# Block products in a dense feed-forward, and the place of a decay chain in a projection

### What is the reference?

```python
def token_mixers(hc, hl, w_in, w_out, sink, w2_f, b_f, w2_b, b_b, gla_g, conv_w, cos, sin, ctx_out):
    ...
    proj = jnp.concatenate([hc, hl], axis=1) @ w_in          # (512, 1024) @ (1024, IN_W)
    (a_q, a_k, a_v, l_q, l_k, l_v, l_gf, l_gb, l_af, l_ab, s_b, s_c, s_x) = jnp.split(proj, offs, axis=-1)
    ...
    la_f = (jax.nn.log_sigmoid((l_af @ w2_f + b_f).astype(F32)) / GLA_TAU).reshape(B, T, GLA_HEADS, GLA_DK)
    la_b = (jax.nn.log_sigmoid((l_ab @ w2_b + b_b).astype(F32)) / GLA_TAU).reshape(B, T, GLA_HEADS, GLA_DK)
    ...
    # chunked linear attention in both directions: cumulative sums of la_f, la_b, their exponentials
    # on keys and queries, chunk states and outputs; windowed attention; short gated convolution

def swiglu(t, w_gu, w_down):                                  # dense: t (512, 1024), D_FF 2816
    g, u = jnp.split(t @ w_gu, 2, axis=-1)
    return (jax.nn.silu(g) * u) @ w_down

def reference(...):
    ...
    for l in range(2):
        # adaLN-modulated RMSNorm -> token_mixers -> gated residual -> adaLN-modulated RMSNorm
        if l % 2 == 0:
            f = swiglu(h2, ffn_w_gu[l // 2], ffn_w_down[l // 2])      # h2: 256 context + 256 latent tokens
        else:
            f = moe_swiglu(h2, router_w[l // 2], expert_w_gu[l // 2], expert_w_down[l // 2])   # top 2 of 8
        # gated residual; in the last layer the latent tokens alone
    return rmsnorm(xl, final_norm_g)
```

### What was edited?

Two things are changed. First, in the dense feed-forward the gate and up tiles of the same 128 hidden columns are taken as a 2x2 block product (two weight matrices, two halves of the contraction, two halves of the tokens) and formed by the seven-product scheme with shared sums. Two of the 22 tiles keep the plain form. GpSimd makes four sums of weight blocks per tile, each of the seven 128x512 weight operands is split by ScalarE and VectorE into one of eight places, and TensorE makes seven products of 4 contraction steps, 3 matmuls each, 256 columns wide. VectorE combines the seven results. The sums of activations are made once. Second, in the second layer's projection the decay logits of both directions are multiplied after the third unit, and the first direction's chain and the second direction's log sigmoid are made during the projection, in other buffers. The load of one group of modulation weights is also moved behind the last gate and up tile, since its buffer now holds activation sums.

```diff
+        fsum = sb("fsum", [P, 2, FJ, T], F32, part)
+        part.close()
         fhi = sb("fhi", [P, FJ, T], F32R, region)
         flo = sb("flo", [P, FJ, T], F32R, region)
         sg = sb("sg", [P, 2, T], F32, region)
-        lraw = sb("lraw", [P, LU, UNIT], F32, region)
+        part = ExitStack()
+        lraw = sb("lraw", [P, LU, UNIT], F32, part)
+        part.close()
+        tm = sb("tm", [P, 19, CTX], F32R, region)
...
+        back_state = state[:, 1, 1:NCH + 1, :].rearrange("p (g c) n -> p g (c n)", g=GT)
+        gt1 = [[gtf[:, 0, :, :], gtt[:, 0, :, :]], [gtf[:, 0, :, :], back_state]]
+        gt2 = [[gtf[:, 1, :, :], gtt[:, 1, :, :]], [gtf[:, 1, :, :], gate[:, 0:2, :]]]
+
+        def wide(x, a):
+            return fsum[:, x, a:a + 2, :].rearrange("p a (b n) -> p (a b) n", n=CTX)
+
+        x12, x22, t3 = wide(1, 9), wide(1, 7), wide(1, 5)
+        t1, t2, t4 = wide(0, 9), wide(0, 7), wide(0, 5)
+        B11, B12, B21, B22 = [(slice(4 * a, 4 * a + 4), slice(CTX * b, CTX * b + CTX)) for a in range(2) for b in range(2)]
+        whf = whi[:, :, :].rearrange("p h n -> p (h n)")
+        wlf = wlo[:, :, :].rearrange("p h n -> p (h n)")
 
...
+        J0, JN, G0 = (2, 0), (FJ - 2, FJ), (0, FJ - 2)
+        PARTS = 7
+        S2, S1, S3, S4 = sq[:, 0, :], sq[:, 1, :], xn[:, 0, :], xn[:, 1, :]
+        S_OF = {1: (S2, 2), 3: (S3, 3), 4: (S1, 1), 6: (S4, 4)}
+        V0 = V_FFN[0]
+
+        def place7(i, p):
+            return (p + (6 + min(max(p // PARTS - 2, 0), 4) if i else 0)) % 8
+
...
+        def part_source(i, p):
+            n, x = p // PARTS, p % PARTS
+            if x in S_OF:
+                return S_OF[x][0]
+            return landed_in(unit_of(i, n, x == 5))[0][:, 0:512] if x == 0 else \
+                landed_in(unit_of(i, n, x == 5))[0][:, 512:1024]
+
...
+        def part_hi_of(act, i, p):
+            n, x = p // PARTS, p % PARTS
+            kind, q = before_part(i, p)
+            if kind == "part":
+                counted(act, part_done, split_used, i, q)
+            else:
+                act.wait_ge(split_used, i * BLOCK + V0 + q + 1)
+            if x in S_OF:
+                act.wait_ge(wsum_ready, 4 * (G0[i] + n) + S_OF[x][1])
+            else:
+                unit_landed(act, i, unit_of(i, n, x == 5))
+            q = place7(i, p)
+            count_one(nc.scalar.activation(whf[:, 512 * q:512 * q + 512], part_source(i, p), ACT.Copy),
+                      part_hi, hi_ready, p)
+
+        def part_lo_of(dve, i, p):
+            counted(dve, part_hi, hi_ready, i, p)
+            q = place7(i, p)
+            count_one(nc.vector.tensor_tensor(wlf[:, 512 * q:512 * q + 512], part_source(i, p),
+                                              whf[:, 512 * q:512 * q + 512].bitcast(F32), ALU.subtract),
+                      part_lo, lo_ready, p)
+
...
+        def decay_steps(l):
+
+            return (2, 4, 5) if l else (PROJ - 3, PROJ - 2, PROJ - 1)
 
...
+                        if l == 1 and m == 0:
+                            pe.wait_ge(abs_done, 2 * GT * l + 2 * GT)
+                            pe.wait_ge(z_out, l + 1)
...
+                    if l == 1 and n == 2:
+                        pe.wait_ge(fm_out[l], 1)
+                        logits_z(l)
...
+            def part_product(i, p):
+                n, x = p // PARTS, p % PARTS
+                g = G0[i] + n
+                counted(pe, part_lo, lo_ready, i, p)
+                if g == 0:
+                    if x in (0, 2):
+                        pe.wait_ge(fh_ready[0], {0: 1, 2: 2}[x])
+                    if x in (1, 3, 4, 5):
+                        pe.wait_ge(tlo_ready, {1: 1, 3: 2, 4: 3, 5: 5}[x])
+                elif x == 0:
+                    pe.wait_ge(first_out, g)
+                elif x in (1, 3, 4, 6):
+                    pe.wait_ge(comb_out, 5 * (g - 1) + {1: 1, 3: 2, 4: 4, 6: 5}[x])
+                if i and n == 0 and x == 3:
+                    pe.wait_ge(down_out[0], i * KT + 1)
+                xh, xl = [(lambda k: hhi[:, k, 0:CTX], lambda k: hlo[:, k, 0:CTX]),
+                          (lambda k: tm[:, k, :], lambda k: tm[:, 4 + k, :]),
+                          (lambda k: hhi[:, 4 + k, 0:CTX], lambda k: hlo[:, 4 + k, 0:CTX]),
+                          (lambda k: tm[:, 8 + k, :], lambda k: tm[:, 12 + k, :]),
+                          (lambda k: hhi[:, k, CTX:T], lambda k: hlo[:, k, CTX:T]),
+                          (lambda k: mr4[:, k, :], lambda k: tm[:, 16 + k, :] if k < 2 else rs2[:, k - 2, :]),
+                          (lambda k: hhi[:, 4 + k, CTX:T], lambda k: hlo[:, 4 + k, CTX:T])][x]
+                bank = (0, 2, 1, 5, 4, 3, 6)[x]
+                for k in range(4):
+                    c = 512 * place7(i, p) + P * k
+                    mm = three(ps[:, bank, 0:CTX], whf[:, c:c + P], wlf[:, c:c + P], xh(k), xl(k),
+                               k == 0, k == 3)
+                count_one(mm, part_done, split_used, p)
 
             def ffn(l, v0, blocks):
                 c0 = q_col(l)
                 xh, xl = lambda k: hhi[:, k, c0:T], lambda k: hlo[:, k, c0:T]
                 for i in range(blocks):
-                    for j in range(FJ):
-                        for part in range(2):
-                            r = 2 * j + part
+                    for j in range(J0[i]):
+                        for half in range(2):
+                            r = 2 * j + half
                             v = v0 + r
-                            pe.wait_ge(lo_ready, i * BLOCK + (v + 1))
-                            if part == 0 and j >= 2:
-                                pe.wait_ge(fh_ready[l], i * FJ + (j - 1))
+                            pe.wait_ge(lo_ready, v + 1)
                             if r >= 2:
-                                fm_tile(v, ps[:, 2 * part + j % 2, c0:T], xh, xl, KT).then_inc(split_used, 1)
+                                fm_tile(v, ps[:, 2 * half + j % 2, c0:T], xh, xl, KT).then_inc(split_used, 1)
                             elif r == 1:
                                 two_tiles(v0, ps[:, 0, c0:T], ps[:, 2, c0:T], xh, xl, normed(2 * l + 1))
-                            if i * BLOCK + r in TURN_AT:
-                                mod_turns(TURN_AT[i * BLOCK + r])
+                            if r in TURN_AT:
+                                mod_turns(TURN_AT[r])
+                    for p in range(PARTS * JN[i]):
+                        part_product(i, p)
+                    pe.wait_ge(comb_out, 5 * (G0[i] + JN[i] - 1) + 4)
...
                     hi(v + H)
-                    if kind == "fm" and f == AQ + 1:
+                    at = decay_steps(l)
+                    if n == at[0]:
                         logits_abs(l, 0)
+                        if l == 1:
+                            logits_abs(l, 1)
                         softplus(l, 0)
-                    if kind == "fm" and f == AQ + 2:
+                        if l == 1:
+                            softplus(l, 1)
+                    if n == at[1]:
                         key_exp(l, 0)
-                    if kind == "fm" and f == AQ + 3:
+                    if n == at[2]:
                         ref_exps(l, 0)
+                        if l == 1:
+                            nc.scalar.preload_act_table_set("silu_and_others")
 
 
...
+            def gate_silu(l, i, n):
+                act.wait_ge(comb_out, 5 * (G0[i] + n) + 5)
+                j = J0[i] + n
+                nc.scalar.activation(sg[:, j % 2, :], sg[:, j % 2, :], ACT.Silu).then_inc(sg_ready[l], 1)
+
...
+            def weight_sum(i, n, m):
+                g = G0[i] + n
+                a1, a2 = (landed_in(unit_of(i, n, up))[0] for up in range(2))
+                out, in0, in1, op, x = [(S1, a2[:, 0:512], a2[:, 512:1024], ALU.add, 4),
+                                        (S2, S1, a1[:, 0:512], ALU.subtract, 1),
+                                        (S3, a1[:, 0:512], a2[:, 0:512], ALU.subtract, 3),
+                                        (S4, a1[:, 512:1024], S2, ALU.subtract, 6)][m]
+                if m < 2:
+                    unit_landed(pool, i, unit_of(i, n, 1 - m))
+                if g:
+                    counted(pool, part_lo, lo_ready, *((i, PARTS * (n - 1) + x) if n else (0, PARTS * (JN[0] - 1) + x)))
+                if m in (1, 3):
+                    pool.wait_ge(wsum_ready, 4 * g + m // 2 + 1)
+                nc.gpsimd.tensor_tensor(out, in0, in1, op).then_inc(wsum_ready, 1)
+
+            def up_lo(l, i, j):
+                pool.wait_ge(fhi_ready[l], i * FJ + (j + 1))
+                nc.gpsimd.tensor_tensor(flo[:, j, :], hf[:, j % 2, :], fhi[:, j, :].bitcast(F32),
+                                        ALU.subtract).then_inc(flo_ready[l], 1)
+
             def ffn(l, blocks):
-                c0 = q_col(l)
+                pool.wait_ge(hlo_done, 2 * KT)
+                for out, (ks, cs) in ((x12, B12), (x22, B22)):
```

(152 more changed lines are left out.)

259 lines of the change are left out of this document (167 added, 92 removed).

### What did one profiled run look like?

The page is one execution under the profiler, slowest core; times in us unless marked ns, Lnnn a source line. Parts: engine busy times, 40 slices in busy tenths (PEclk is TensorE's granted clock), DMA queues, the critical chain, the costliest instruction groups (busy, mean ns, idle before and its releaser), DMA issues.

```text
span 1383.1 us, 19620 instructions
## 1 busy us (share of the span) xinstructions
PE 1283.0 (93%) x7072; PEld 1012.5 (73%) x7072; DVE 812.3 (59%) x1185; ACT 685.8 (50%) x977; POOL 116.6 (8%) x86
## 2 busy tenths in 40 slices
PE   5999976899999999999999976788999999999997
PEld 1788743458688888888877964476888888888876
DVE  2322687753532332322335377666988988988896
ACT  5423352642622211322325344355877877887784
POOL 2200000003011100111120000011000000000070
PEclk9999988899999999999999997899999999999999
DMA  9432255256123321323312443627999999999995
GB/s 360 147 109 90 92 198 184 99 180 255 61 92 101 131 73 61 107 91 123 106 53 85 141 133 137 244 105 285 402 354 375 387 369 351 403 371 354 393 381 209
DMA packets 96847, 283.30 MB, mean 205 GB/s; under 512 B 8704, under 2 KB 10256, under 8 KB 96528
## 3 DMA queue, kind: packets, MB, share of 16 engines
q1 hardware_dynamic: 90880, 264.27, 53.2%
q0 software_dynamic: 3600, 12.58, 2.4%
q10 hardware_dynamic: 2304, 5.58, 1.0%
HBM read 270.86 MB, written 11.53 MB: 204 GB/s over the span
## 4 chain that ended last, share of the span: by engine, by line
PE 81%; DVE 8%; ACT 5%; DMA 3%; issue 2%; SPq 0%; ACTq 0%; DVEq 0%
PE ps L746 13%; PE ps L748 13%; PE ps L747 13%; PE ps L1177 6%; PE ps L1178 6%; PE ps L1179 6%; PE ps L1194 3%; PE ps L1196 3%; PE ps L1192 3%; PE ps L723 2%; DMA raw<-in_w_mod 2%; PE ps L840 2%; PE ps L839 2%; PE ps L841 2%; PE ps L1009 1%
## 5 line engine op out<-in xcount | busy, mean ns | idle before, releaser
L627 DVE TENSOR_TENSOR wlo<-raw,whi 128x1024 fp32r<-128x1024 f32 (+2 forms) x271 | 351.1, 1311 | 262.0 <-ACT whi L622 260.3
L622 ACT ACTIVATE whi<-raw 128x1024 fp32r<-128x1024 f32 (+2 forms) x271 | 298.2, 1107 | 217.2 <-PE ps L748 138.1
L746 PE MATMUL ps<-hhi,whi 128*128 128x512 f32 (+1 forms) x736 | 275.8, 375 | 5.5 <-DVE hlo L1822 3.7
L747 PE MATMUL ps<-hlo,whi 128*128 128x512 f32 (+1 forms) x736 | 273.0, 371 | 0.0
L748 PE MATMUL ps<-hhi,wlo 128*128 128x512 f32 (+1 forms) x736 | 273.0, 371 | 0.0
L746 PEld LDWEIGHTS ps<-hhi,whi 128*128 128x128 f32 x736 | 138.9, 189 | 39.1 <-issue 9.5
L748 PEld LDWEIGHTS ps<-hhi,wlo 128*128 128x128 f32 x736 | 138.9, 189 | 26.0
L747 PEld LDWEIGHTS ps<-hlo,whi 128*128 128x128 f32 x736 | 139.0, 189 | 25.3
L627 DVE TENSOR_TENSOR xlo<-raw,xhi 128x1024 fp32r<-128x1024 f32 (+1 forms) x98 | 134.5, 1376 | 29.0 <-ACT xhi L622 28.2
L622 ACT ACTIVATE xhi<-raw 128x1024 fp32r<-128x1024 f32 (+1 forms) x98 | 114.3, 1167 | 37.8 <-PE ps L1196 19.6
L1177 PE MATMUL ps<-whi,hs_hi 128*128 128x512 f32 (+1 forms) x256 | 95.4, 373 | 0.9 <-DVE hs_lo L2185 0.9
(11 more groups left out here) (321 smaller groups left out, 2060.0 us busy)
## 6 DMA issues: line engine op xcount, KB each, us to landing
raw<-in_w_gu SPq DMA_DIRECT2D x230, 512.0 KB, 5.9
raw<-in_w_dn SPq DMA_DIRECT2D x80, 704.0 KB, 8.3
raw<-in_w_mod SPq DMA_DIRECT2D x68, 512.0 KB, 4.5
raw<-in_w_fm SPq DMA_DIRECT2D x32, 512.0 KB, 3.5
raw<-in_w_out SPq DMA_DIRECT2D x16, 512.0 KB, 4.0
y_rows<-zrow POOLq DMA_DIRECT2D x1, 5120.0 KB, 20.7
mraw<-in_w_mod SPq DMA_DIRECT2D x8, 512.0 KB, 6.7
raw<-in_w_tg SPq DMA_DIRECT2D x8, 512.0 KB, 3.5
```

The costliest lines, as they stand in the source:

```text
L622: nc.scalar.activation(high(v)[:, 0:cols], src[:, 0:cols], ACT.Copy).then_inc(hi_ready, 1)
L627: nc.vector.tensor_tensor(low(v)[:, 0:cols], landed_in(v)[0][:, 0:cols], high(v)[:, 0:cols].bitcast(F32), ALU.subtract).then_inc(lo_ready, 1)
L746: nc.tensor.matmul(outp, whs, xh, start=first, stop=False)
L747: nc.tensor.matmul(outp, whs, xl, start=False, stop=False)
```

### How fast was the old version?

| | before |
|---|---|
| median of 3 runs | 1390.84 us (1389.04 to 1391.88) |
| profiled execution, its span | 1384.94 us, 1383.1 us |
| mean granted TensorE clock | 0.973 |
| busy: PE, VectorE, ScalarE, GpSimd | 1283.0, 812.3, 685.8, 116.6 us |
| VectorE, remainder of one weight unit (128x1024), mean | 1311 ns |
| ScalarE, high part of one weight unit (128x1024), mean | 1107 ns |
| 725 to 800 us (second projection): PE, VectorE, ScalarE busy | 73.66, 34.68, 34.90 us |

### What did the forecast say?

The prediction took TensorE to bound the dense feed-forward. It summed 32 us from the tiles, minus 4 for activation sums and the turn to down products, plus 9 from the decay chain: 37 us saved, so 1354 us, between 1340 and 1372.

### What happened to the run time?

The edit hardly moved the run time (+0.44%).

The kernel after the change took 1398.49 us (median of 5 runs, 1392.3 to 1401.13), the kernel before 1390.84 us beside it: a ratio of 1.0044 with a 95% interval of 1.0026 to 1.0062. It is slower by 0.44%. The profiled execution took 1392.3 us, with a span of 1389.7 us against 1383.1.

What follows compares the result with a forecast made beforehand.

Steps and rivals of the forecast that it cites:

- TensorE is the limit: Dense feed-forward, 363 to 500 us: TensorE is busy for all of it, so a saving of matmul time is saved at the end.
- 84 matmuls of 256 columns are 9.6 us, so 20 tiles save 32 us: Gate and up pairs: seven block products take 9.6 us instead of 11.2, removing 32 us over 20 changed tiles.
- VectorE needs an estimated 7.5 us per tile: Changed tiles: VectorE's seven splits, five combinations and one product take 7.5 us, under the tile's 9.6 us.
- The slower side: Changed tiles: VectorE and GpSimd slow each other, 12 us a tile, 16 us lost against 9 won, about 1398 us; chance 0.03.
- 4 us for the sums at the start and the turn to the down products: Dense feed-forward: forming activation sums before the first product and turning to the down products take 4 us off the saving.
- The early decay chain is worth 9 us: Second layer: moving about 12 us of the chain and 1.3 us of table load into the projection saves 9 us net.

### Why was the prediction wrong?

The forecast was 1354 us (1340 to 1372), faster with a chance of 0.95; the kernel took 1398.49 us and was slower by 0.44%.

**The main cause.** The new tiles gave GpSimd four sums and VectorE 13 instructions each, and these two engines took turns whenever a VectorE instruction had both inputs in SBUF: a split of 512 elements took 0.68 us with GpSimd at rest and 1.72 us when a GpSimd sum was running. VectorE became the pacer, busy for 20.00 of 20 us in the middle of the stream, and a tile of seven products took 10.92 us in place of the plain tile's 11.2. At that pace twenty tiles gave 5.6 us where 32 had been forecast: of the 1.28 us that leaving out the eighth product is worth in a tile, 1.0 was lost again. With GpSimd's sums cut to 8 columns in 18 of the 20 tiles and everything else kept, a tile took 9.92 us and the kernel 1378.1 us, 20.4 us less and below the kernel before. The Trainium skill, "SBUF — State Buffer", section "Who interferes with whom", states the rule: "A DVE instruction with two SBUF inputs contends with a GpSimd instruction that reads SBUF". The trace agrees, and also with that page's statement, in the section "SBUF: two separate sides", that whichever of the two starts first has the shared ports for the whole instruction: a split ended 0.54 us after the GpSimd sum it had met, and a combination with one input in PSUM kept 0.68 us beside a running sum.

**The second cause, the start.** Forming the activation sums and splitting two of them before the first seven-product tile held VectorE for 16.6 us (363.75 to 380.3). The additions of 128x1024 took 2.1 to 3.35 us, since they too took turns with sums on GpSimd; the same shape took 1.23 us with GpSimd at rest. TensorE waited 15.4 us and then ran nine matmuls 0.43 us apart at the lower clock, another 1.8 us. With these sums cut to 2 columns of 256 the wait was 4.1 us and the kernel took 1388.9 us, 9.6 us less; with both cuts together it took 1369.3 us.

**The sum of it.** The forecast of 1354 us was missed by 44.5 us. By the pace of a tile and the stretches of the traces, the tiles account for 26.4 (5.6 us won, not 32), the start for 13.2 (17.2 us lost, not 4) and the decay chain for 1.2 (7.8 us won, not 9). The other 4 us are not fully accounted for; among them are 2.0 us that TensorE waited at the first seven-product tile.

Point by point:

- *TensorE is the limit, so matmul time saved is saved at the end.* True before the change, where TensorE was busy for all of the 137 us from 363 to 500. It stopped being true through the change: in the same stretch VectorE's work rose from 43.6 to 122 us. A saving on the limiting engine lasts until the next engine is the limit.
- *84 matmuls of 256 columns are 9.6 us, so 20 tiles save 32 us.* Slightly too good. 0.114 us from start to start was one of two paces that the trace before already showed: in the second projection 24 such matmuls ran 0.114 us apart (752 to 755 us), but 96 ran 0.118 apart (777 to 788 us). The tiles ran at 0.118, a tile took 9.92 us undisturbed, and the ceiling was 20 x 1.28 = 26 us.
- *VectorE needs an estimated 7.5 us per tile, so it stays below.* This is the step that failed. As a sum of undisturbed instructions it was nearly right: VectorE's busy time was 16.57 us in 20 us, or 8.2 us per tile, with GpSimd's sums cut short. It took each engine's work by itself. VectorE's 8 instructions of 0.6 us with both inputs in SBUF and GpSimd's 5 of 1.3 us, taking turns, are already 11.3 us by this estimate, near the 10.92 measured (some of GpSimd's time lies beside VectorE's combinations from PSUM).
- *The slower side: the two engines slow each other and a tile takes 12 us.* This was the mechanism, named and given a chance of 0.03. Its tile was too slow (12 for 10.92), so its tiles were to lose 16 us where the tiles measured won 5.6. Its result of 1398 us was hit by luck: the start, which it did not price, lost 17.2 us in their place.
- *4 us for the sums at the start and the turn to the down products.* Mis-sized: 15.4 us of waiting and 1.8 us of slow matmuls at the start alone. The forecast has no row for them as a chain: VectorE's five sums and two splits at the 1.23 us of an undisturbed one would have been 8.6 us by estimate, behind 2.4 us of GpSimd's first sum; beside GpSimd's other sums they took 16.6 us.
- *The early decay chain is worth 9 us.* Right. The stretch from the feed-forward's last product to the end of the second mixing went from 218.7 to 210.9 us, and with the chain put back alone that stretch was 219.4 us and the kernel took 1407.9 us, 9.4 us more. The projection gave up some 3 us of that gain, from the feed-forward's last product to the end of the gate's activation 77.7 us before (723.1 to 800.8) and 80.9 after (737.4 to 818.3); but the wait for the PSUM banks of the logits that was feared is not seen there, only 0.8 us for a split that stood behind the chain in VectorE's queue.

### What carries over to other kernels?

Before work is given to an idle GpSimd beside a VectorE stream, add its time to VectorE's own wherever VectorE reads two operands from SBUF: here four sums a tile on GpSimd cost the kernel as much as four more instructions on VectorE (1398.5 and 1399.3 us). When a product scheme trades matmuls for element-wise work, sum that work for each tile and for each engine group, and also once for the preparation, as a chain in front of the first product. An engine's idle share before a change is a budget only for instructions that may run beside its neighbours'.

### What was not expected of the hardware?

Matmuls of 256 columns, each with its own weight load, have two paces at full granted clock: 0.118 us from start to start in the tiles (84 in 9.92 us), 0.114 us elsewhere. The length of the stream does not decide it: in the kernel before some 180 of them ran 0.113 us apart near the end of the second mixing (922 to 942 us), and groups of 24 ran 0.118 apart among the experts. What decides it was not tried. After a wait of 15.4 us TensorE ran nine matmuls at the lower of its two clock levels (1.2 GHz, with a granted clock of 0.77 over 385 to 395 us: 0.43 us for 512 columns, where 0.2333 us is the pace at 2.4 GHz). GpSimd loses by the turns too: its 512-element sums took 1.29 us alone and 1.75 us beside VectorE's splits in the stream of tiles, and 2.25 us at the start beside VectorE's instructions of 1024 elements.
